# Gathers of 120 partitions, with the other eight partitions' picks spread over a further group of four tiles

## The diff under test

The gathers of a pick take partitions 0 to 119 only. The 64 picks of each of the partitions 120 to 127 are dealt over sixteen partitions, four to each, as a further group (number 8 of now 17) of four tiles with all 128 partitions. For it the expert numbers and weights are laid out as pairs, and eight small transfers copy the pairs of one partition to sixteen; `h2` of the eight tokens is expanded on ScalarE, transposed on TensorE into the banks of `h2_rows` and copied to SBUF ahead of the transposes for `h2_rows` itself. That copy takes the place of one of the seven old homes, so down tiles have ten buffers.

```diff
 PER = 4
-PICK_GROUPS = PICKS // PER
+
+
+ROWS = 120
+SPREAD = P - ROWS
+SHARE = P // SPREAD
+SPREAD_GROUP = 8
+PICK_GROUPS = PICKS // PER + 1
+PICK_TILES = PER * PICK_GROUPS
...
+
+def own(n):
+
+    return n if n < PER * SPREAD_GROUP else n - PER
...
-HOMES = 7
+HOMES = 6
 DOWN_RING, UP_RING = HOMES + 4, RING - 4
...
-        expert_f = at("expert_f", [P, 4, TOPK], o + 41 * KB)
+        pair = at("pair", [P, 4, TOPK, 2], o + 36 * KB + 256)
+        expert_f, weight = pair[:, :, :, 0], pair[:, :, :, 1]
+        pair_s = at("pair_s", [P, PER, 2], o + 41 * KB + 640)
+        expert_s = at("expert_s", [P, PER], o + 41 * KB + 672, U32)
...
-        home_last = at("home_last", [P, D], o + 42 * KB)
+
+        h2_st = at("h2_st", [P, C, P], o + 42 * KB)
+        h2_s = at("h2_s", [P, D], o + 42 * KB)
...
-        homes = [home_xr, home_mod, home_xn2, home_last, home_h2t, home_keys, home_query]
+        homes = [home_xr, home_mod, home_xn2, home_h2t, home_keys, home_query]
         down_row = homes + [slot[s] for s in LEFT[:4]]
...
+        token, spread_token = v("same_token")[:, 0:T], v("spread_token")
...
                 tiles(END["out_1"], N_TILES)
+                sp.wait_ge(experts_ready, 2)
+                for t in range(SPREAD):
+                    sp.dma_start(pair_s[SHARE * t:SHARE * (t + 1), :, :],
+                                 pair[ROWS + t:ROWS + t + 1, :, :, :])\
+                      .then_inc(spread_landed, 16)
...
                 for kind, n in GATHERS:
                     if kind == "down":
                         s = n % DOWN_RING
-                        if n % (PICKS // 2) == 0:
-                            pool.wait_ge(experts_ready, n // (PICKS // 2) + 1)
+                        if n == 0:
+                            pool.wait_ge(experts_ready, 1)
+                        elif n == PER * SPREAD_GROUP:
+                            pool.wait_ge(spread_chosen, 1)
+                        elif n == PER * (SPREAD_GROUP + 1):
+                            pool.wait_ge(experts_ready, 2)
                         if n >= DOWN_RING:
                             pool.wait_ge(dots_done, n - DOWN_RING + 1)
                         elif n >= HOMES:
...
-                        pool.indirect_dma_start(
-                            down_row[s][:, :], None, down,
-                            bass.IndirectOffsetOnAxis(ap=expert[:, column(n):column(n) + 1], axis=0),
-                            bounds_check=N_EXPERTS - 1, oob_is_err=False).then_inc(down_landed[s], 16)
+                        if n // PER == SPREAD_GROUP:
+                            pool.indirect_dma_start(
+                                down_row[s][:, :], None, down,
+                                bass.IndirectOffsetOnAxis(ap=expert_s[:, n % PER:n % PER + 1], axis=0),
+                                bounds_check=N_EXPERTS - 1, oob_is_err=False).then_inc(down_landed[s], 16)
+                        else:
+                            c = column(own(n))
+                            pool.indirect_dma_start(
+                                down_row[s][0:ROWS, :], None, down,
+                                bass.IndirectOffsetOnAxis(ap=expert[0:ROWS, c:c + 1], axis=0),
+                                bounds_check=N_EXPERTS - 1, oob_is_err=False).then_inc(down_landed[s], 16)
                     else:
                         s = n % UP_RING
                         if n % PER == 0:
                             pool.wait_ge(ups_done, n - UP_RING + 1)
                         else:
                             pool.wait_ge(tile_used, N_TILES - UP_RING + n + 1)
-                        pool.indirect_dma_start(
-                            up_row[s][:, :], None, up,
-                            bass.IndirectOffsetOnAxis(ap=up_rows[:, n:n + 1], axis=0),
-                            bounds_check=N_EXPERTS - 1, oob_is_err=False).then_inc(up_landed[s], 16)
+                        if n // PER == SPREAD_GROUP:
+                            pool.indirect_dma_start(
+                                up_row[s][:, :], None, up,
+                                bass.IndirectOffsetOnAxis(ap=up_rows_s[:, n % PER:n % PER + 1], axis=0),
+                                bounds_check=N_EXPERTS - 1, oob_is_err=False).then_inc(up_landed[s], 16)
+                        else:
+                            pool.indirect_dma_start(
+                                up_row[s][0:ROWS, :], None, up,
+                                bass.IndirectOffsetOnAxis(ap=up_rows[0:ROWS, own(n):own(n) + 1], axis=0),
+                                bounds_check=N_EXPERTS - 1, oob_is_err=False).then_inc(up_landed[s], 16)
...
                 pe.wait_ge(sub_copied, 2)
+                pe.wait_ge(h2st_ready, 1)
                 for cc in range(C):
+                    mm = pe.transpose(h2_rows[:, cc * P:(cc + 1) * P],
+                                      h2_st[:, cc, :], ident)
+                    if cc % 4 == 3:
+                        mm.then_inc(h2s_done, 1)
+                for cc in range(C):
+                    if cc % 4 == 0:
+                        pe.wait_ge(h2s_copied, cc // 4 + 1)
                     mm = pe.transpose(h2_rows[:, cc * P:(cc + 1) * P], h2_t[:, cc, :], ident)
                 mm.then_inc(h2r_done, 1)
                 product("gate2_0", 2, cond_lhs, t0=5, opened=True)
                 pe.wait_ge(qr_copied, 2)
                 def weighted_sum(n, g, rows):
+                    held = P if n // PER == SPREAD_GROUP else ROWS
                     for h in range(2):
-                        mm = pe.matmul(bank[g][h * T:(h + 1) * T, :], diag[n // PER % DIAGS][:, n % PER, :],
-                                       rows[:, h * BANK:(h + 1) * BANK], start=(n == 0), stop=(n == PICKS - 1))
+                        mm = pe.matmul(bank[g][h * T:(h + 1) * T, :], diag[n // PER % DIAGS][0:held, n % PER, :],
+                                       rows[0:held, h * BANK:(h + 1) * BANK],
+                                       start=(n == 0), stop=(n == PICK_TILES - 1))
                     return mm
-                for n in range(PICKS):
+                for n in range(PICK_TILES):
                     s = n % UP_RING
                     if n % PER == 0:
                         pe.wait_ge(diag_ready, n + PER)
                     pe.wait_ge(up_landed[s], 16 * (n // UP_RING + 1))
                     left = weighted_sum(n, 0, up_row[s][:, 0:HALF])
                     right = weighted_sum(n, 1, up_row[s][:, HALF:D])
-                    if n < PICKS - 1:
+                    if n < PICK_TILES - 1:
                         right.then_inc(ups_done, 1)
...
+                act.wait_ge(h2_even, C // 2)
+                act.wait_ge(h2_odd, C // 2)
+                act.activation(h2_st[:, :, :].rearrange("p c (t n) -> p c t n", n=SHARE),
+                               h2_t[:, :, T - SPREAD:T].unsqueeze(3).to_broadcast([P, C, SPREAD, SHARE]),
+                               ACT.Copy).then_inc(h2st_ready, 1)
...
+                for q in range(4):
+                    act.wait_ge(h2s_done, q + 1)
+                    act.activation(h2_s[:, q * BANK:(q + 1) * BANK], bank[4 + q][:, :], ACT.Copy)\
+                       .then_inc(h2s_copied, 1)
                 top_weights(1)
                 for k in range(PICK_GROUPS):
                     act.wait_ge(dots_done, PER * (k + 1))
-                    act.activation(gelus[:, PER * k:PER * (k + 1)], dots[:, PER * k:PER * (k + 1)],
-                                   ACT.Gelu).then_inc(gelu_done, 1)
+                    first = own(PER * k)
+                    if k == SPREAD_GROUP:
+                        act.activation(gelus_s[:, :], dots_s[:, :], ACT.Gelu).then_inc(gelu_done, 1)
+                    else:
+                        act.activation(gelus[0:ROWS, first:first + PER], dots[0:ROWS, first:first + PER],
+                                       ACT.Gelu).then_inc(gelu_done, 1)
                     act.wait_ge(acts_ready, k + 1)
                     if k >= DIAGS:
                         act.wait_ge(ups_done, PER * (k - DIAGS + 1))
                     for n in range(PER):
-                        act.activation(diag[k % DIAGS][:, n, :], v("token"), ACT.Identity,
-                                       scale=acts[:, PER * k + n:PER * k + n + 1]).then_inc(diag_ready, 1)
+                        if k == SPREAD_GROUP:
+                            act.activation(diag[k % DIAGS][:, n, :], spread_token, ACT.Identity,
+                                           scale=acts_s[:, n:n + 1]).then_inc(diag_ready, 1)
+                        else:
+                            act.activation(diag[k % DIAGS][0:ROWS, n, :], token[0:ROWS, :], ACT.Identity,
+                                           scale=acts[0:ROWS, first + n:first + n + 1]).then_inc(diag_ready, 1)
...
                 def weighted(k):
-                    cols = slice(PER * k, PER * (k + 1))
                     dve.wait_ge(gelu_done, k + 1)
```

(59 more changed lines are left out.)

## The program it belongs to

```python
idx = jnp.take_along_axis(cidx, pos, axis=-1)      # 16 experts for each token and head
gate = jax.nn.softmax(top, axis=-1)

def block(args):
    hb, ib, gb = args
    u = expert_down[ib]
    a = jnp.einsum('td,thkd->thk', hb, u).astype(jnp.float32)
    act = (jax.nn.gelu(a, approximate=False) * gb).astype(hb.dtype)
    vv = expert_up[ib]
    return jnp.einsum('thk,thkd->td', act, vv)
```

## The kernel as it stood

| what | before |
|---|---|
| median of three runs | 849.8 us |
| the profiled execution | 851.34 us; its longest span 849.5 us |
| spans of the eight cores | 837.6 to 849.5 us |
| busy of the span: TensorE, VectorE, GpSimd | 606.5, 218.8, 127.4 us |
| chain that ended last: DMA, TensorE | 74%, 19% |

### One profiled run, no edit

How to read it: one execution, slowest core, us unless ns; L and a number is a source line. 1 busy time by engine, 2 the same in 40 slices (tenths; PEclk the granted TensorE clock), 3 DMA queues, 4 the chain that set the end, 5 groups by cost and what they waited for, 6 DMA issues and landing times.

```text
span 849.5 us, 5796 instructions; the slowest of 8 cores (837.6 to 849.5 us)
## 1 busy us (share of the span) xinstructions
PE 606.5 (71%) x2352; PEld 207.1 (24%) x2352; DVE 218.8 (26%) x393; ACT 62.2 (7%) x155; POOL 127.4 (15%) x132
## 2 busy tenths in 40 slices
PE   2867688999997767676577767777654565757767
PEld 0222243344421222121122222222111121212222
DVE  1000010102000000000100001066558575478781
ACT  0110010012000000010000001011001101001110
POOL 0000000000000000000000000002336564466631
PEclk9899977788878899998989999999987786889989
DMA  9999999999999999999999999999999999889962
GB/s 272 327 335 336 343 342 345 343 346 343 342 343 343 341 342 341 343 344 338 342 343 344 343 345 339 347 345 334 349 336 324 335 344 344 265 258 320 346 222 90
DMA packets 33450, 276.50 MB, mean 325 GB/s; under 512 B 11746, under 2 KB 12002, under 8 KB 12266
## 3 DMA queue, kind: packets, MB, share of 16 engines
q1 hardware_dynamic: 14992, 207.63, 71.7%
q0 software_dynamic: 18432, 68.51, 23.9%
HBM read 341.32 MB, written 0.52 MB: 402 GB/s over the span
## 4 chain that ended last, share of the span: by engine, by line
DMA 74%; PE 19%; issue 4%; DVE 1%; POOL 1%; SPq 0%; ACT 0%; POOLq 0%; DVEq 0%
DMA slot_pair<-stream 54%; PE bank L365 11%; DMA slot_pair<-up,up_rows 8%; DMA home_keys<-down,expert 4%; PE bank L440 4%; DMA home_h2t<-down,expert 4%; PE bank L626 4%; DMA home_mod<-down,expert 3%; DMA slot_pair<-down,expert 2%; DVE products_b L1003 1%; POOL slot_pair L348 0%; POOL slot_pair L336 0%; PE h_rows L475 0%; PE h_rows L615 0%; PE h_rows L462 0%
## 5 line engine op out<-in xcount | busy, mean ns | idle before, releaser
L365 PE MATMUL bank<-slot_pair,cond_rep 128*64 128x512 f32 x768 | 210.2, 697 | 109.5 <-DMA slot_pair<-stream 109.4
L626 PE MATMUL bank<-slot_pair,diag 128*64 128x512 f32 x512 | 135.1, 689 | 74.9 <-DMA slot_pair<-up,up_rows 60.6
L365 PE MATMUL bank<-slot_pair,h_t 128*64 128x512 f32 x448 | 120.3, 695 | 21.1 <-DMA slot_pair<-stream 20.0
L365 PEld LDWEIGHTS bank<-slot_pair,cond_rep 128*64 128x64 f32 x768 | 59.6, 157 | 252.1 <-issue 127.7
L336 POOL DMA_INDIRECT home_xr<-down,expert x6 | 6.1, 1012 | 577.5 <-DVE expert L977 576.2
L626 PEld LDWEIGHTS bank<-slot_pair,diag 128*64 128x64 f32 x512 | 45.9, 158 | 164.4 <-issue 163.0
L348 POOL DMA_INDIRECT slot_pair<-up,up_rows x64 | 63.3, 988 | 98.5 <-PE bank L626 41.7
L365 PEld LDWEIGHTS bank<-slot_pair,h_t 128*64 128x64 f32 x448 | 36.0, 156 | 100.3 <-issue 76.8
L799 DVE TENSOR_TENSOR small<-h_rows,vec 128x8 f32<-128x8 f32 x8 | 1.0, 166 | 174.2 <-PE h_rows L384 174.2
L365 PE MATMUL bank<-slot_pair,m_t 128*64 128x512 f32 x128 | 34.2, 683 | 13.7 <-DMA slot_pair<-stream 12.9
L440 PE MATMUL bank<-slot_pair,h_t 128*128 128x512 f32 x64 | 33.9, 701 | 0.3 <-DMA slot_pair<-stream 0.3
(11 more groups left out here) (174 smaller groups left out, 339.3 us busy)
## 6 DMA issues: line engine op xcount, KB each, us to landing
slot_pair<-stream SPq DMA_DIRECT2D x97, 2048.0 KB, 32.8
xr<-x_rows SPq DMA_DIRECT2D x1, 1024.0 KB, 14.7
pool_wt<-pool_w SPq DMA_DIRECT2D x1, 1024.0 KB, 36.3
keys<-keys_t SPq DMA_DIRECT2D x1, 1024.0 KB, 35.7
slot_pair<-up,up_rows POOLq DMA_INDIRECT x64
vec<-vec_in SPq DMA_DIRECT2D x1, 488.5 KB, 6.0
slot_pair<-down,expert POOLq DMA_INDIRECT x22
out<-x SPq DMA_DIRECT2D x1, 256.0 KB, 2.1
```

The costliest lines, as they stand in the source:

```text
L365: mm = pe.matmul(bank[b][h * T:(h + 1) * T, :], lhs(cc), w[:, c, h, :], start=(cc == 0 and not opened), stop=(cc == 2 * count - 1))
L626: mm = pe.matmul(bank[g][h * T:(h + 1) * T, :], diag[n // PER % DIAGS][:, n % PER, :], rows[:, h * BANK:(h + 1) * BANK], start=(n == 0), s ...
```

## Expected

The prediction took transfers to bound the gather stage from about 615 us; 850 us, less 9 us of regained idle transfer time, plus 3 us for the added group, gave 844 us, between 828 and 863 us.

## Measured

New time over old: 1.1587, so slower.

The changed kernel takes 985.32 us (median of four runs) beside 850.81 us for the kernel before: ratio 1.1587, 95% interval 1.1557 to 1.1618. The profiled span is 985.6 us, against 849.5 us before.

What follows compares the result with a forecast made beforehand.

Steps and rivals of the forecast that it cites:

- dealt anew: Expert-row gathers: 120 rows divide over sixteen DMA engines differently from 128, so which engine carries which row changes; bytes stay the same.
- 9 us of idle transfer time regained: Gather-only stage, from about 615 us: most of 12.4 us of idle transfer time comes back, 9 us.
- 10 us lost if one engine is left out: Saturated gathers, some 150 us: fifteen engines carry 16/15 of the rows, which adds 10 us.
- a dealing that shifts from gather to gather: Condition for the 9 us in the gather stage: heavy tokens no longer stay with one engine.
- uneven loads: Share dips at 720 to 760 us (0.84) and 800 to 820 us (0.82), read as sixteen engines loaded unequally.
- The stage of gathers alone: From about 615 us to the end the kernel only gathers expert rows, bound by transfers at DMA share 0.97.
- The strongest way to a slower kernel: One fixed engine left out of every 120-row gather: 10 us more, with 3 us for tiles 863 us; slower overall 0.32.
- The cost of the added group: Four added tiles (8 us GpSimd issue, 9 us VectorE, both with slack), h2 expansion, one row buffer less: charged 3 us.

## Looking back

### Why the prediction was wrong

**The main cause.** Gathers of 120 partitions nearly double the time that the transfer of one expert row takes: 309 ns at the median in the kernel before, 594 ns after the change, with all sixteen DMA engines busy (share 1.00, 202 GB/s instead of 343 GB/s at 0.97). With the gathers made 128 partitions wide again, the eight extra ones out of bounds so that nothing is fetched for them, and all the rest of the change kept, a row took 309 ns and the kernel 869.5 us beside 858.56 us for the kernel before on the same chip; with gathers of 120 partitions and nothing else of the change, a row took 618 ns and the kernel 968.2 us beside the same 858.56 us, though it left out the picks of 8 partitions in 128. The change itself measured 985.32 us beside 850.81 us.

**Why a row is slower.** The same row numbers, gathered by 64 partitions, took 309 ns a row when they landed in partitions 32 to 95 and 626 ns when they landed in 64 to 127. So a gather is not slow merely because it names fewer than 128 partitions, and the rows that it reads are not the cause. It is not a fixed price for each row either. In the records of all transfers of the changed kernel, from 640 us on and over all eight cores, a row took 309 ns at the median while at most four transfers of 512 bytes or more were in flight, and 602 ns while sixteen or more were. In the kernel before it took 309 ns in both cases. With 64 partitions it was 316 and 628 ns landing in 64 to 127, and 309 ns in both cases landing in 32 to 95. In these two kernels, then, a row is slower beside many others in flight or it is not, and where the rows land decides which. The landing partitions alone do not explain the change, though: its gathers of 120 partitions and those of 128 with the last eight out of bounds land their rows in the same partitions, and a row took 594 ns in the one and 309 ns in the other. Other counts were slow too: 616 ns with 64 partitions from 0, 554 ns with 112. Why some gathers have slow rows was not shown. No record here tells which engine carried which row, so how the rows of a gather are dealt over the sixteen engines stays open; that the dealing is behind it was the author's assumption.

**The step that failed.** The prediction said that the change moves the same bytes and that the rows would be "dealt anew", and priced that only by how evenly the engines share the rows: 9 us of idle transfer time regained, or 10 us lost if one engine is left out. Both kept the length of a row's transfer as it was, without a reason. That length is what changed, from 309 to 594 ns. The gather queue took 324 us of each engine instead of 203 us, 121 of the 136 us that the profiled span grew. That stands in the place of the 9 us: no run shows them, nor a dealing that shifts from gather to gather.

**The regained idle time.** The prediction took stretches in which the DMA share was below 1 for time that evenly loaded engines would win back. The share did rise, from 0.84 to 0.98 between 720 and 760 us, but with slow transfers: 202 GB/s where the dip had 270. With the gathers 128 partitions wide again, core 7, on which the kernel before and the change are read, shows a dip there again, 0.79 at 263 GB/s. A busy engine was read as one that moves bytes at its pace. That a gather counts as landed only with its last part does show: in the kernel before, one down gather, into `home_xn`, was issued at 669.7 us, its recorded increments of the semaphore came between 675.62 and 694.01 us, and VectorE, which had waited 1.54 us for it, began its product at 694.04 us. Which engine's part was the last the trace does not tell, so uneven loads were the author's reading of the dips and not a finding. The stage of gathers alone also begins later than the prediction read it, when the last transfer of the weight stream ends, at 629 us and not at about 615 us; no term of its sum hangs on that.

**The strongest way to a slower kernel.** The prediction's was a fixed engine left out of every 120-row gather, for 863 us. Fifteen engines out of sixteen would give a share of 0.94 at most, and it was 1.00 from 640 to 720 us. With gathers of 120 partitions and nothing else of the change, sixteen or more transfers of 512 bytes or more were in flight for 80% of the time from 640 to 720 us. Both speak against it, though not beyond doubt, since the share is not exact to a few hundredths (1.03 was seen in one stretch) and up to nineteen transfers were counted at once. An even spread over the engines would fit the share of 1.00, but it is worth nothing here when a row takes 594 ns instead of 309 ns.

**The cost of the added group.** The four tiles, the lost row buffer and the expansion of `h2` were set at 3 us together, because GpSimd and VectorE have slack. All of the change but the narrow gathers, with three small VectorE instructions that this run adds, cost 11 us (869.5 - 858.56, ratio 1.0126, interval 1.0067 to 1.0185), so this term was too small too. The start of the gathers is not it: the first was issued at 587.6 us in that run (median of the cores), and at 587.0 us on the same chip with gathers of 120 partitions and nothing else of the change. Which of the parts takes the 11 us stays open. What makes the dips in the kernel before was not settled either.

### What to carry to other kernels

Read the DMA share and the GB/s together: here a share of 1.00 came with 202 GB/s, and one of 0.97 with 343 GB/s. Before the width or the place of a gather is changed, expect that the time of a row can change with it, and read that time from the transfers' records; here 128 partitions, or 64 that start at 32, ran at 309 ns a row, and 120, 112, 64 from 0 and 64 from 64 at 554 to 626 ns (medians). To skip rows of a gather, keep its 128 partitions and put the row numbers out of bounds: that cost 9 ns for a skipped row in the kernel before (the mean of its 4-byte transfers, the skipped rows among them).

### What the runs showed of the hardware

- The weight stream was slower too beside the slow gathers: from 580 to 620 us, when the first gathers are in flight, its 16 KB transfers took 618 ns at the median in the kernel before, 934 ns in the changed kernel, and 670 ns in the changed kernel with gathers 128 partitions wide.
- A gather of 120 partitions leaves as many packets as one of 128: 18,432 for 128 gathers, 144 each, in the kernel with 120 partitions, but 16,384, 128 each, with 112, and 10,240, 80 each, with 64. All that are not rows of 8,192 bytes are of 4 bytes. The issue of an up gather on GpSimd took 1081 ns at the mean in the changed kernel against 988 ns in the kernel before.
- With 64 partitions from 0, and with 64 landing in 32 to 95, TensorE was busy 40.00 of 40 us from 680 to 720 us at a granted clock of 0.50, the lowest of the levels 0.50, 0.81 and 1.00 in the clock records of these runs; in the 40 us from 600 us the kernel that lands in 32 to 95 had been busy 29.34 us at 0.80. The kernel that lands in 64 to 127, too, ran at 0.50 there, busy 32.96 us. Their gather matmuls contract over 64 and 32 partitions; those of the kernel before contract over 128 and had 0.79 in the same stretch, busy 22.66 us. No run here separates the cause.
